# GpSimd makes 34 low parts of u tiles, and VectorE takes 34 gathered rows in an earlier stage

### Which function is being tuned?

```python
q = (xt @ wq).reshape(T, 8, 2, 128)                     # 8 heads, two half queries
s = einsum('thpd,hpnd->thpn', q, keys)                  # 128 keys per half
ts, ti = lax.top_k(s, 16)
cand_s = ts[:, :, 0, :, None] + ts[:, :, 1, None, :]    # 16 x 16 candidates
best_s, pos = lax.top_k(cand_s, 16)                     # idx: 16 of 16384 experts per head
gate = softmax(best_s)
hu  = einsum('chkd,cd->chk', u[idx], x)                 # 128 experts per token
act = gelu(hu) * gate
out = einsum('chk,chkd->cd', act, v[idx])
```

### What does the change do?

GpSimd makes the low part of 16 u tiles (one per query block) and of 18 more (every second tile of the three `picks`), between its gathers, with a semaphore of its own; VectorE's `picks` make 6 lows instead of 12. VectorE uses 4 rows per query block instead of 3 and 12 per `picks` instead of 6, so 34 more ahead of the gate stage (100 instead of 66); the gate stage has 118 rows instead of 152, and the v stage begins at the same row, 218, as before. In `picks` the pauses at which lows and rows are put in are six fixed ones. The places of some ScalarE steps in its order (`EXP_AFTER`, `GELU_AFTER`) move by up to 11 places.

```diff
@@ -67,10 +67,10 @@
     return U_GATE + b * (U_TAIL - U_GATE) // NBAT
 
 
-ROWS_RANK = 3
-ROWS_PICK = 6
+ROWS_RANK = 4
+ROWS_PICK = 12
 B_ROW0 = ROWS_RANK * NM + ROWS_PICK * DTI
-V_ROW0 = B_ROW0 + 152
+V_ROW0 = B_ROW0 + 118
 
 
 def batch_rows(b):
@@ -85,9 +85,21 @@
 
 RANKED = (TA, TB, 0, 1, 2)
 ROWS_AFTER = {2: TA, 4: TB}
-EXP_AFTER = {5: TA, 13: TB, 39: 0, 51: 1, 63: 2}
+EXP_AFTER = {5: TA, 13: TB, 38: 0, 50: 1, 62: 2}
 KEYS_AFTER = {8: TB, 33: 0, 45: 1, 57: 2}
-GELU_AFTER = {29: 0, 56: 1}
+GELU_AFTER = {18: 0, 53: 1}
+POOL_LOWS = ([U_TOP + 1 + m for m in range(NM)]
+             + [U_RANK + 12 * t + 2 + 2 * i for t in range(DTI) for i in range(6)])
+POOL_LOW_AT = {SLOTS + ROWS_RANK * m: U_TOP + 1 + m for m in range(NM)}
+POOL_LOW_AT.update({SLOTS + ROWS_RANK * NM + ROWS_PICK * t + 2 * i: U_RANK + 12 * t + 2 + 2 * i
+                    for t in range(DTI) for i in range(6)})
+PAUSES = (0, 2, 4, 6, 7, 10)
+
+
+def lows_by(n):
+
+    by_pool = sum(p <= n for p in POOL_LOWS)
+    return n in POOL_LOWS, by_pool if n in POOL_LOWS else n + 1 - by_pool
 
 
 def row_of(r, u, v):
@@ -327,7 +339,8 @@
-        s_lo = sem("lo_ready")
+        s_lo = sem("lo_by_dve")
+        s_lp = sem("lo_by_pool")
@@ -385,7 +398,8 @@
 
             def after_u(n):
 
-                sp.wait_ge(s_lo, n + 1)
+                by_pool, made = lows_by(n)
+                sp.wait_ge(s_lp if by_pool else s_lo, made)
                 load_raw(n + RAWS)
                 if n % 2 == 1 and n >= 3:
                     store_gelu((n - 3) // 2)
@@ -467,7 +481,7 @@
                 if n // JG + 1 < NG:
                     load_gates(n // JG + 1, n % JG)
                 if n + RAWS < NKEY:
-                    sp.wait_ge(s_lo, NKEY + n + 1)
+                    sp.wait_ge(s_lo, lows_by(NKEY + n)[1])
                     load_raw(NKEY + n + RAWS)
 
             sp.wait_ge(s_y, 1)
@@ -650,7 +664,8 @@
 
             def dense_u(n):
 
-                pe.wait_ge(s_lo, n + 1)
+                by_pool, made = lows_by(n)
+                pe.wait_ge(s_lp if by_pool else s_lo, made)
                 if n >= 2:
                     pe.wait_ge(s_ge, n - 1)
                 out = ps[3][:, (n % 2) * 512:(n % 2) * 512 + DT]
@@ -723,7 +738,7 @@
 
             for n in range(NKEY):
 
-                pe.wait_ge(s_lo, NKEY + n + 1)
+                pe.wait_ge(s_lo, lows_by(NKEY + n)[1])
                 pe.wait_ge(s_al, n + 1)
                 for t in range(DTI):
                     w = slice(t * P, (t + 1) * P)
@@ -997,6 +1012,11 @@
             pool.wait_ge(s_top, 2)
             for r in range(NROW):
                 t, c, table = row_of(r, u_d, v_d)
+                if r in POOL_LOW_AT:
+                    n = POOL_LOW_AT[r]
+                    pool.wait_ge(s_hi, n + 1)
+                    nc.gpsimd.tensor_tensor(lo[:, n % 2, :], raw[:, n % RAWS, :], hi[:, n % 2, :].bitcast(F32),
+                                            ALU.subtract).then_inc(s_lp, 1)
                 if r == NPICK:
                     pool.wait_ge(s_mv, 48)
                 if r >= SLOTS:
@@ -1180,11 +1200,18 @@
                 lows = list(lows)
 
                 rows = list(rows)
+                paused = [0]
 
                 def pause():
+
+                    k = paused[0]
+                    paused[0] += 1
+                    if rows and k not in PAUSES:
+                        return
                     if lows:
                         low(lows.pop(0))
-                    if rows and len(lows) % 2 == 0:
+                    if rows:
+                        row(rows.pop(0))
                         row(rows.pop(0))
 
                 nc.vector.tensor_copy(keyf[0:w], tsi[0:w, slot].rearrange("p (h a) k -> p a h k", a=2)).then_inc(s_kf, 1)
@@ -1208,12 +1235,9 @@
                         ins = rank(h, cand[0:w, h, :])
                     link(ins)
                     pause()
-                    if len(lows) > 10 - a:
-                        pause()
                 g3 = ijg[0:w, t, 2, :].rearrange("p (h k) -> p h k", h=PH)
                 nc.vector.tensor_tensor(g3, bv[0:w], bv[0:w, :, 0:1].broadcast_to([w, PH, TOPK]),
                                         ALU.subtract).then_inc(s_top, 1)
-                assert t not in EXP_AFTER.values() or lows[0] - 1 == [n for n in EXP_AFTER if EXP_AFTER[n] == t][0]
 
                 band, off, shift, mask = (bc[0:w, i] for i in range(4))
                 link(nc.vector.tensor_single_scalar(band, bi[0:w], 4, ALU.logical_shift_right))
@@ -1253,8 +1277,7 @@
                 nc.vector.tensor_tensor(g3, g3, gst[0:w, 1, :].unsqueeze(2).broadcast_to([w, PH, TOPK]),
                                         ALU.mult).then_inc(s_top, 1)
                 dve.wait_ge(s_top, 2 * n + 2)
-                while lows or rows:
-                    pause()
+                assert not lows and not rows
 
             def row(r):
 
@@ -1297,12 +1320,11 @@
             picks(TB, 1, range(9, U_TOP + 1))
             for m in range(NM):
                 key_ranks("b", m, range(DTI))
-                low(U_TOP + m + 1)
                 for r in range(ROWS_RANK * m, ROWS_RANK * (m + 1)):
                     row(r)
             for t in range(DTI):
                 r0 = ROWS_RANK * NM + ROWS_PICK * t
-                picks(t, t, range(U_RANK + 12 * t + 1, U_RANK + 12 * t + 13), range(r0, r0 + ROWS_PICK))
+                picks(t, t, range(U_RANK + 12 * t + 1, U_RANK + 12 * t + 13, 2), range(r0, r0 + ROWS_PICK))
 
             iota = cols[:, COLS["iota"]:COLS["iota"] + NKEY]
             dve.wait_ge(s_kt3, DTI)
```

### What does the profiler show before the change?

How to read it: one execution, slowest core, us unless ns; L and a number is a source line. 1 busy time by engine, 2 the same in 40 slices (tenths; PEclk the granted TensorE clock), 3 DMA queues, 4 the chain that set the end, 5 groups by cost and what they waited for, 6 DMA issues and landing times.

```text
span 1925.9 us, 22943 instructions
## 1 busy us (share of the span) xinstructions
PE 1649.8 (86%) x8237; PEld 1441.1 (75%) x8237; DVE 1455.9 (76%) x2648; ACT 752.5 (39%) x1243; POOL 669.5 (35%) x517
## 2 busy tenths in 40 slices
PE   4995434688969999899979998999999999999997
PEld 3774323466869777799979998999878778777876
DVE  2429884312777799977789999997689789888986
ACT  1121111210234222244477887886333333333332
POOL 0049920000001133311146666665244334444440
PEclk8998655899979999999989998999999999999999
DMA  4210500011437587777779999999999999999995
GB/s 162 66 45 22 58 0 1 11 44 55 165 96 243 181 290 272 235 238 234 235 261 393 394 396 378 389 399 395 349 377 391 337 376 385 377 372 383 386 338 191
DMA packets 162199, 477.43 MB, mean 248 GB/s; under 512 B 27823, under 2 KB 61295, under 8 KB 159783
## 3 DMA queue, kind: packets, MB, share of 16 engines
q1 hardware_dynamic: 106791, 274.62, 41.2%
q0 software_dynamic: 55296, 201.35, 27.7%
HBM read 420.93 MB, written 54.42 MB: 247 GB/s over the span
## 4 chain that ended last, share of the span: by engine, by line
PE 57%; DVE 32%; issue 5%; ACT 3%; DMA 2%; DVEq 0%; SPq 0%; ACTq 0%
PE ps L732 22%; PE ps L660 16%; PE ps L503 9%; DVE ring L1273 7%; DVE cacc L1379 4%; DVE lo L1158 3%; PE ps L710 2%; PE ps L513 2%; DVE gA L1320 2%; DVE gB L1320 2%; DVE acc L1277 2%; DVE tsi L1173 2%; DVE tsi L1170 2%; DVE sm L1171 2%; DVE tsv L1172 1%
## 5 line engine op out<-in xcount | busy, mean ns | idle before, releaser
L1004 POOL DMA_INDIRECT ring<-in_u,idx x192 | 270.0, 1406 | 733.7 <-DVE hu L1273 354.4
L1158 DVE TENSOR_TENSOR lo<-raw,hi 128x1024 fp32r<-128x1024 f32 x256 | 313.4, 1224 | 142.6 <-ACT hi L861 138.1
L861 ACT ACTIVATE hi<-raw 128x1024 fp32r<-128x1024 f32 x256 | 270.4, 1057 | 325.2 <-PE ps L732 321.7
L1004 POOL DMA_INDIRECT ring<-in_v,idx x192 | 273.0, 1422 | 356.9 <-DVE acc L1277 343.0
L660 PE MATMUL ps<-xh,hi 128*128 128x384 f32 x1024 | 357.8, 349 | 27.2 <-DVE lo L1158 27.2
L660 PE MATMUL ps<-xl,hi 128*128 128x384 f32 x1024 | 349.2, 341 | 0.0
L660 PE MATMUL ps<-xh,lo 128*128 128x384 f32 x1024 | 348.5, 340 | 0.0
L732 PE MATMUL ps<-hi,ah 128*128 128x512 f32 x768 | 239.5, 393 | 18.5 <-DVE al L1350 18.2
L1277 DVE SCALAR_TENSOR_TENSOR acc<-ring,hu,acc 128x1024 f32<-128x1024 f32 x192 | 245.7, 1280 | 1.6
L732 PE MATMUL ps<-lo,ah 128*128 128x512 f32 x768 | 239.0, 393 | 0.0
L732 PE MATMUL ps<-hi,al 128*128 128x512 f32 x768 | 238.4, 392 | 0.0
(11 more groups left out here) (175 smaller groups left out, 2069.5 us busy)
## 6 DMA issues: line engine op xcount, KB each, us to landing
raw<-in_uT SPq DMA_DIRECT2D x128, 512.0 KB
raw<-in_v SPq DMA_DIRECT2D x128, 512.0 KB
wring<-in_wblk SPq DMA_DIRECT2D x56, 512.0 KB
gelu_matrix<-gest SPq DMA_DIRECT2D x64, 384.0 KB
gate_matrix<-Gs SPq DMA_DIRECT2D x16, 1536.0 KB
Gl<-gate_matrix SPq DMA_DIRECT2D x128, 192.0 KB
gel<-gelu_matrix SPq DMA_DIRECT2D x128, 192.0 KB
ring<-in_u,idx POOLq DMA_INDIRECT x192
```

The costliest lines, as they stand in the source:

```text
L861: nc.scalar.activation(hi[:, s % 2, :], raw[:, s % RAWS, :], ACT.Copy).then_inc(s_hi, 1)
L1004: pool.indirect_dma_start(ring[:, r % SLOTS, :], None, table, bass.IndirectOffsetOnAxis(idx[:, t, c:c + 1], 0)).then_inc(g_in[r % SLOTS], 16)
L1158: nc.vector.tensor_tensor(lo[:, s % 2, :], raw[:, s % RAWS, :], hi[:, s % 2, :].bitcast(F32), ALU.subtract).then_inc(s_lo, 1)
```

### How fast was the old version?

| what | us |
|---|---|
| time of the profiled execution | 1927.72 |
| span of its profile | 1925.9 |
| TensorE matmul busy, over the span | 1649.8 (86%) |
| VectorE busy | 1455.9 (76%) |
| ScalarE busy | 752.5 (39%) |
| GpSimd busy | 669.5 (35%) |
| ScalarE GELU of one u tile (`gest`, L887), mean | 0.491 |
| ScalarE `hi` of one tile (L861), mean | 1.057 |
| TensorE, 24 matmuls of one u tile in the chain of waits | 4.17 to 4.18 |

### What happened to the run time?

About level: a run takes 0.37% more time than it did.

The changed kernel takes 1937.98 us (median of 20 runs), the kernel before 1929.12 us (median of 20 runs): the ratio is 1.0037, 95% interval 1.002 to 1.0054. By the medians it is slower by about 9 us, by the ratio by about 7, where about 26 us faster was forecast. One of the changed kernel's 20 runs, 2534.14 us at a granted clock of 0.64, is left out of the ratio.

A forecast was written before the change was run, and what follows sets the result against it. The prediction took TensorE to bound the query blocks, and VectorE with the transfers the gate stage, where TensorE would become the limit. Sum: 1928.6 - 30 (gate stage) + 5 (ranking), about 1903 us, range 1882 to 1930.

The forecast's parts named there:

- VectorE and the transfers bound the gate stage: Gate stage: VectorE busy 345 of 365 us and a DMA share of 0.98 together set its length; TensorE busy 327.
- the 42 to 44 that the prediction reckoned: Gate stage: 34 rows of 1.22 us, each with a short read behind, leave VectorE, some 42 to 44 us.
- TensorE's 38 us of idle time would come off with the rows: Gate stage: TensorE becomes the limit; at most its idle 38 us ahead of the gate matmuls comes off, 30 taken.
- the query blocks hide GpSimd's lows: Query blocks: a GpSimd low of about 2.4 us is hidden in a 10 us block, with four gathers beside it.
- the ranking loses 5 us: Ranking: GELU, hi and GpSimd's low take 3.95 us against 4.18, about even; 18 tiles allowed 0.3 us each.
- its way to the other side: Ranking and query blocks: GpSimd's low slows to 4 us or more beside VectorE, 52 us lost; slower by over 0.5%: 0.10.
- the 30 us expected in the gate stage: Gate stage: gain taken from the at most 38 us of TensorE idle time, since three engines then stand close together.

### Why was the prediction wrong?

The kernel became slower because the ranking and the passage into it lost 9.8 us, most of it to GpSimd's low parts, and because the rows taken from the gate stage gave nothing back: what TensorE waits for there is a chain of ScalarE operations.

**That VectorE and the transfers bound the gate stage: wrong, and the largest part of the miss.** The prediction read VectorE's 345 of 365 us busy and a DMA share of 0.98 as the limit. With 34 of the stage's rows left out of the kernel before, VectorE fell to 311 us and the share to 0.92, and the kernel took 1927.0 us against 1929.9, no difference clear of noise. Between tiles 69 and 122 the stage took 355.9 us before, 355.7 with the change and 355.2 without the rows. A busy share of 95% was no limit here. With the change the rows took 35 us off VectorE in this stage, not the 42 to 44 that the prediction reckoned, and VectorE spent the time waiting: 32.5 us for `hi` ahead of its lows, where it had been 15.7, and 21.3 us ahead of its next gate matrix (`gA`), where it had been 1.9.

**That TensorE's 38 us of idle time would come off with the rows: the step that failed.** TensorE's own work was reckoned rightly: it is busy 327 us before and 328 with the change, and a gate batch with one u tile takes 5.51 us in either kernel. But the idle time belongs to the gate batches with no u tile behind them. There TensorE waits 3.77 us for ScalarE, which copies the old batch (2.08 us) before it multiplies the gates of the next (1.83 us), and then mostly runs part of its matmuls at half the clock: 12.45 us from tile to tile as the median, where 5.51 and one gate batch of 1.50 would be 7.0. The one passage of the changed kernel behind which the clock held took 10.87 us, so of the 5.4 us some 3.8 are the wait and 1.6 the clock. Nine such passages between tiles 69 and 122 make 49 us, and leaving rows out gave none of it back. The profile called 26.7 of the 38 us "issue", and the prediction gave them to VectorE and the transfers without following what ended one of them. With the multiplication put ahead of the copy the wait fell to 1.98 us at seven of nine places, and the changed kernel to 1907.6 us, 0.989 of the kernel before beside it where it had been 1.004: about 28 us less, by one reordering on ScalarE. The same reordering in the kernel before gave 1916.4 us, against 1933.2 of the kernel before beside it. There VectorE (338 of 346 us) and the DMA share (1.01) did become a limit, so with the shorter chain the rows taken from the stage are worth about 11.6 us of trace time, and nothing without it.

**That the query blocks hide GpSimd's lows: right for the blocks.** They take 144.7 us from tile 16 to tile 31 in every kernel. Only the passage behind them lost 2.2 us, where GpSimd's last lows stand behind gathers and VectorE's next low behind a fourth row.

**That the ranking loses 5 us: the mechanism was partly right, and the term too small.** The way from one tile's matmuls to the low part of the tile after next was put at 3.95 us against 4.18; where nothing disturbs GpSimd that holds: at tile 47 the low took 2.39 us, and TensorE did not wait for it. From tile to tile against the kernel before, the tiles whose low GpSimd makes came 4.7 us later in sum, near the 5 us allowed. The tiles between them, whose low VectorE makes, came another 2.8 us later, and nothing had been allowed for those. So the ranking lost 7.6 us, because GpSimd's low and VectorE's operations with two operands in memory exclude each other, which the prediction had only as its way to the other side, and which holds up VectorE's own lows too. Groups by line, GpSimd's lows of the changed kernel in the ranking (the 18, and one of the query blocks that falls into the window), then in the query blocks:

```profile
L1018 POOL TENSOR_TENSOR lo<-raw,hi 128x1024 fp32r<-128x1024 f32 x19 | 51.5, 2712 | 51.7 <-ACT hi L876 51.7
...
L1018 POOL TENSOR_TENSOR lo<-raw,hi 128x1024 fp32r<-128x1024 f32 x15 | 35.5, 2368 | 38.3 <-ACT hi L876 38.1
```

In the query blocks VectorE mostly runs operations with one input, and a low takes 2.37 us, as estimated; in the ranking it takes 2.71 in the mean and up to 3.40. VectorE pays more: it is busy 164 us instead of 134.5. The ranking's operations by line, the changed kernel and then the kernel before:

```profile
L1264 DVE TENSOR_TENSOR oneh<-oneh 128x2048 bf16<-128x2048 bf16 (+2 forms) x9 | 13.2, 1465 | 0.2
L1261 DVE TENSOR_TENSOR oneh<-oneh,keyx 128x4096 bf16<-128x4096 bf16 x3 | 11.2, 3743 | 0.0
```

```profile
L1240 DVE TENSOR_TENSOR oneh<-oneh 128x2048 bf16<-128x2048 bf16 (+2 forms) x9 | 7.0, 775 | 0.0
L1237 DVE TENSOR_TENSOR oneh<-oneh,keyx 128x4096 bf16<-128x4096 bf16 x3 | 6.9, 2287 | 0.0
```

The same operations take 0.7 and 1.5 us longer each, which is time spent waiting, shown as busy. With GpSimd's lows of the ranking given back to VectorE the loss from tile 34 on was 0.2 us and the kernel took 1930.1 us; with them cut to half the columns, and VectorE's order left as changed, it was 1.9 us. So it is the length of GpSimd's operation and not VectorE's new order that costs most of it.

The sum then: nothing for the 30 us expected in the gate stage, and 9.8 us lost ahead of it for the 5 us expected: 2.2 in the passage, which had no term in the prediction, and 7.6 in the ranking. The two medians lie 8.9 us apart.

### What carries over to other kernels?

Before work is taken off a busy engine, take the engine that paces the stage, and follow two or three of its waits to the instruction that ended them: here a wait called "issue", 3.77 us long each time and at the same place of the loop, was a chain on another engine. A stage whose period does not change when 35 us of work leave it was not bound by that work, and one run with the work left out tells so before any is moved. Work given to GpSimd is not free for VectorE: put it beside operations that a trace shows unharmed, here `MAX8`, `FIND_INDEX8` and `MATCH_REPLACE8`, and keep it off a path that has 0.2 us to spare.

### What did the runs show of the hardware?

GpSimd's low and VectorE's operations with two operands exclude each other by whole instructions. From the timeline of the changed kernel, in the ranking:

```profile
894.83 1.22 DVE L1296 CUSTOM_DVE_ANT_0 ring<-ring,xtok 128x1024 f32<-128x1024 f32 x1
895.05 3.25 POOL L1018 TENSOR_TENSOR lo<-raw,hi 128x1024 fp32r<-128x1024 f32 x1 [1.73 <-ACT hi L876]
895.98 4.47 DVE L1261 TENSOR_TENSOR oneh<-oneh,keyx 128x4096 bf16<-128x4096 bf16 x1
```

And beside a query block:

```profile
699.65 0.28 DVE L1193 FIND_INDEX8 tsi<-tsv,sm 128x8 uint32<-128x128 f32 x1
699.69 2.36 POOL L1018 TENSOR_TENSOR lo<-raw,hi 128x1024 fp32r<-128x1024 f32 x1
699.97 0.29 DVE L1189 MAX8 tsv<-sm 128x8 f32<-128x128 f32 x1
700.38 0.28 DVE L1190 FIND_INDEX8 tsi<-tsv,sm 128x8 uint32<-128x128 f32 x1
```

The low begins at 895.05 while a row is running, and takes 3.25 us: about 0.9 until the row ends, and its own 2.36. VectorE's next multiplication begins at 895.98 and takes 4.47 us: about 2.2 until the low ends, and its own 2.28. `MAX8` and `FIND_INDEX8`, with one input each, keep their 0.29 and 0.28 us. The Trainium skill, page "SBUF — State Buffer", section "Who interferes with whom", says that a VectorE instruction with two inputs in SBUF contends with a GpSimd instruction that reads SBUF, that the shared ports are an exclusive lock and issue order decides who blocks, and that a VectorE instruction with at most one such input, outside the two-port modes, does not contend; the three cases above agree, in both orders of issue.

One input alone does not spare an operation. From the ranking of the changed kernel again:

```profile
886.48 2.49 POOL L1018 TENSOR_TENSOR lo<-raw,hi 128x1024 fp32r<-128x1024 f32 x1 [3.71 <-ACT hi L876]
886.65 2.42 DVE L1248 TENSOR_SCALAR bc<-bc 128x128 uint32<-128x128 uint32 x1
```

This `TENSOR_SCALAR` reads one tile, and takes 0.22 us where no low runs beside it.

TensorE's clock falls behind most of the 3.77 us waits. By stretch, the changed kernel, ahead of such a wait and behind it, and then, from the changed kernel with the gates ahead of the copy, behind two waits of 1.98 us:

```profile
1085.00:1090.00 5.00, 5.00 (x34) 4.91 (x32) 3.87 (x5) 4.66 (x10) 2.35 (x3) 1.00 1.02 415
...
1094.00:1099.00 5.00, 5.00 (x20) 5.00 (x21) 3.59 (x6) 2.20 (x3) 1.99 (x2) 0.50 0.99 323
```

```profile
1045.00:1050.00 5.00, 4.98 (x33) 5.00 (x34) 5.00 (x8) 5.00 (x8) 3.38 (x2) 1.00 0.97 303
...
1081.60:1086.60 5.00, 4.99 (x24) 5.00 (x25) 5.00 (x8) 5.00 (x8) 3.38 (x2) 0.66 0.64 256
```

Behind the long wait shown the granted clock is 0.50 (1.2 of 2.4 GHz) over 5 us, and the twelve gate matmuls take 2.90 us instead of 1.50. Of the nine long waits between tiles 69 and 122 of this kernel, three look like this one, behind five the mean over 5 us is 0.66 to 0.72, and behind one it stays at 1.00. With the gates ahead of the copy it is 0.66 behind five of the nine shorter waits and stays at 1.00 behind four; both outcomes stand behind waits of 1.98 us, so the length of the wait alone does not tell which comes. Part of what a wait costs comes after it.
